# The last expert's second weights by output columns, with the next layer's low rank products, squares and sums unit by unit

### What does this kernel compute?

```python
xe = jax.vmap(lambda hb, ib: hb[ib])(h, idx)                 # 16 experts, 32 tokens each
hid = jax.nn.silu(jnp.einsum('becd,edf->becf', xe, w1)) * jnp.einsum('becd,edf->becf', xe, w3)
ye = jnp.einsum('becf,efd->becd', hid, w2) * gate[..., None]  # w2: 2048 x 1024 for each expert
xl_new = xl_new + gt2 * scatter(ye, idx)                      # rows added back
x = rmsnorm(xl_new, g_final)
# second block
h = rms_norm(x, g_in)
z = h @ w_in
cq, ckv, kpe, q_s, k_s, v_s, gate = split_cols(z, EVEN_SPLITS)   # 256 + 128 + 32 columns come first
q = rms_norm(cq, g_q_a) @ w_q_up
```

### What was edited?

The last expert's w2 is laid out anew on the host: each of its four units now holds all 2048 rows for 256 of the 1024 output columns. The low rank weights are loaded behind the first of these four units, no longer behind the last. For each unit u TensorE multiplies (`last_columns`), VectorE copies, two products scatter (`last_scatter`), VectorE adds pieces 2u and 2u+1, and ScalarE squares and scales them (`new_rows`); TensorE runs the low rank products of those pieces for both token tiles. The sums of squares of units 0 to 2 run behind the last scatter, those of unit 3 between the last low rank products of the two tiles. The scatter products are now full 128 row products in banks 4 and 5, and the low rank sums stand in banks 6 and 7.

```diff
--- before.py
+++ after.py
@@ -282,7 +282,11 @@
     for e_ in range(E):
         for n in ("w1", "w3", "w2"):
             for k in range(4):
-                k_ = 4 if n == "w2" else 2
+
+                last = e_ == E - 1 and n == "w2"
+                if last and k == 1:
+                    unit(("e", "a"), unit_rows("t_e_a", 8, 416), 8, 416, 6)
+                k_ = 16 if last else 4 if n == "w2" else 2
                 unit((n, e_, k), A["t_" + n][4 * e_ + k].rearrange("p (k w) -> p k w", k=k_), k_, SLOT // k_,
                      FIRST[n_u] if n_u < 11 else SLOTS[(n_u - 11) % NSLOT])
                 if n_u in (4, 5, 10):
@@ -295,7 +299,7 @@
 
     TURNS = (5, 6, 0, 1, 7, 3, 2)
     LATER = [(6, None), (0, 1), (7, 7), (3, 2)] + [(TURNS[2 * n % 7], TURNS[(2 * n + 1) % 7]) for n in range(len(later) - 4)]
-    for (key, w), (slot, hslot) in zip(later, LATER):
+    for (key, w), (slot, hslot) in zip(later[1:], LATER[1:]):
         k_ = 2 if key == ("qup",) else 8
         unit(key, unit_rows("t_" + "_".join(map(str, key)), k_, w), k_, w, slot, hslot, hoff=2048 if slot == hslot else 0)
         if key == ("qup",):
@@ -375,7 +379,7 @@
     EQ = [reg(7168 + 256 * i, 256) for i in range(2)]
     GT = [reg(7680 + 256 * i, 256) for i in range(2)]
     XE0 = reg(5632, 8, 32)
-    KORD = [4 * dh + c for c in range(4) for dh in range(2)]
+    YL = reg(6144, 1024)
     sqs = reg(8192, 4, 512)
     dg = reg(8192, 4, 128)
     sq4 = reg(10240, 256)
@@ -392,7 +396,7 @@
     def scattered(e_, k):
 
         if e_ == E - 1:
-            return ("sc", e_, KORD.index(k)), 0
+            return ("sc", e_, k), 0
         return ("sc", e_, k // 2), 256 * (k % 2)
 
     def extra(off, k):
@@ -1036,15 +1040,15 @@
 
         def scatter(e_):
 
-            for j in range(8 if e_ == E - 1 else 4):
-                banks.take(("sc", e_, j), (ALL6 if j < 6 else (j,)) if e_ == E - 1 else (4 + j,))
+            for j in range(4):
+                banks.take(("sc", e_, j), (4 + j,))
             pe.wait_ge(("gt", e_), out_of(("w2", e_)), *[banks.was[scattered(e_, k)[0]] for k in range(8)])
             for c in range(4):
                 for dh in range(2):
                     key, o = scattered(e_, 4 * dh + c)
                     m = pe.e.matmul(PS[:, banks.of[key], o:o + 256], YE[e_ % 2][64 * dh:64 * dh + 64, 128 * c:128 * c + 128],
                                     GT[e_ % 2][64 * dh:64 * dh + 64, :], start=True, stop=True)
-                m.then_inc(*pe.mark(("scat", e_, c), *([("scatter", e_)] if c == 3 else [])))
+            m.then_inc(*pe.mark(("scatter", e_)))
 
         for e_ in range(E):
             if e_ == 5:
@@ -1068,6 +1072,8 @@
             up("w3", e_, b3)
             pe.wait_ge(("hb", e_))
             transposes(pe, ("ht", e_), B4, [HB[e_ % 2][:, 128 * s:128 * s + 128] for s in range(4)])
+            if e_ == E - 1:
+                break
             b = banks.take(("w2", e_), B4)
             pe.wait_ge(banks.was["w2", e_], out_of(("ht", e_)))
             for j in range(4):
@@ -1081,32 +1087,73 @@
                 m.then_inc(*pe.mark(used(("w2", e_, j)), *([("w2", e_)] if j == 3 else [])))
             if e_ < 4:
                 gather(e_ + 1, B4)
-        scatter(E - 1)
+        def last_columns(u):
+
+            key = ("w2", E - 1, u)
+            b = banks.take(key, B4)
+            pe.wait_ge(banks.was[key], out_of(("ht", E - 1)), ("load", key))
+            for j in range(4):
+                for s in range(4):
+                    m = pe.e.matmul(PS[32 * s:32 * s + 32, b, 0:256], HT[(E - 1) % 2][:, 128 * s + 32 * j:128 * s + 32 * j + 32],
+                                    place[key][:, 4 * j + s, :], start=j == 0, stop=j == 3)
+            m.then_inc(*pe.mark(used(key), key))
+
+        def last_scatter(u):
+
+            for k in (2 * u, 2 * u + 1):
+                banks.take(("sc", E - 1, k), (4 + k % 2,))
+            for k in (2 * u, 2 * u + 1):
+                pe.wait_ge(("gt", E - 1), out_of(("w2", E - 1, u)), banks.was["sc", E - 1, k])
+                m = pe.e.matmul(PS[:, 4 + k % 2, 0:256], YL[:, 128 * k:128 * k + 128], GT[(E - 1) % 2], start=True, stop=True)
+            m.then_inc(*pe.mark(("scat", E - 1, u)))
 
         pe.stage("even")
-        def low_rank(i):
-
-            b = banks.take(("za", i), ALL6)
+        def low_rank(u, i):
+
+
+            for k in (2 * u, 2 * u + 1):
+                pe.wait_ge(("weighted", k), ("xa", E - 1, k))
+                m = pe.e.matmul(PS[:, OB[i], 0:416], XT[:, k, 128 * i:128 * i + 128], place["e", "a"][:, k, :], start=k == 0,
+                                stop=k == 7)
+            if u == 3:
+                m.then_inc(*pe.mark(("za", i), *([used(("e", "a"))] if i else [])))
+
+        def squares(u):
+
+            pe.wait_ge(("sqs", u), "gg")
+            for k in (2 * u, 2 * u + 1):
+                for i in range(2):
+                    m = pe.e.matmul(PS[:, banks.of["ss", i], 0:2], sqs[:, u, 256 * (k % 2) + 128 * i:256 * (k % 2) + 128 * i + 128],
+                                    gg[:, k, :], start=k == 0, stop=k == 7)
+            if u == 3:
+                m.then_inc(*pe.mark("ss"))
+
+        last_columns(0)
+        last_scatter(0)
+        for i in range(2):
+            banks.take(("za", i), (OB[i],))
+        for i in range(2):
             pe.wait_ge(banks.was["za", i])
-            for k in KORD:
-                pe.wait_ge(("weighted", k), ("xa", E - 1, k))
-                m = pe.e.matmul(PS[:, b, 0:416], XT[:, k, 128 * i:128 * i + 128], place["e", "a"][:, k, :], start=k == KORD[0],
-                                stop=k == KORD[-1])
-            m.then_inc(*pe.mark(("za", i), *([used(("e", "a"))] if i else [])))
-
-        low_rank(0)
-        for i in range(2):
-            banks.take(("ss", i), ALL6)
+            low_rank(0, i)
+        last_columns(1)
+        last_scatter(1)
+        for i in range(2):
+            low_rank(1, i)
+        last_columns(2)
+        last_scatter(2)
+        low_rank(2, 0)
+        last_columns(3)
+        low_rank(2, 1)
+        last_scatter(3)
+        for i in range(2):
+            banks.take(("ss", i), B4)
         for i in range(2):
             pe.wait_ge(banks.was["ss", i])
-        for k in KORD:
-            c, dh = k % 4, k // 4
-            pe.wait_ge(("sqs", c), "gg")
-            for i in range(2):
-                m = pe.e.matmul(PS[:, banks.of["ss", i], 0:2], sqs[:, c, 256 * dh + 128 * i:256 * dh + 128 * i + 128],
-                                gg[:, k, :], start=k == KORD[0], stop=k == KORD[-1])
-        m.then_inc(*pe.mark("ss"))
-        low_rank(1)
+        for u in range(3):
+            squares(u)
+        low_rank(3, 0)
+        squares(3)
+        low_rank(3, 1)
 
         def spread_rows(name, n):
 
@@ -1617,26 +1664,36 @@
                 *dve.mark(("gt", e_), out_of(("row", e_))))
             if e_:
                 dve.wait_ge(("scatter", e_ - 1))
-                for k in KORD:
+                for k in range(8):
                     add_rows(e_ - 1, k)
             dve.wait_ge(("w3", e_), out_of(("w1", e_)))
             dve.e.tensor_tensor(HB[m], PS[:, banks.of["w3", e_], :], HB[m], ALU.mult).then_inc(
                 *dve.mark(("hb", e_), out_of(("w3", e_))))
+            if e_ == E - 1:
+                break
             dve.wait_ge(("w2", e_))
             copy_out(dve, ("w2", e_), YE[m], PS[:, banks.of["w2", e_], :])
             if e_ < 4:
                 gathered(e_ + 1)
 
         dve.stage("even")
-        for c in range(4):
-            dve.wait_ge(("scat", E - 1, c), ("xa", E - 2, 7))
-            for k in (c, 4 + c):
+        def he_low(u):
+            for k in (2 * u, 2 * u + 1):
+                dve.wait_ge(("he hi", k), "gg", ("xa", E - 1, k))
+                dve.e.scalar_tensor_tensor(out=HE[1][:, k, :], in0=XT[:, k, :], scalar=gfe[:, k:k + 1],
+                                           in1=HE[0][:, k, :].bitcast(F32), op0=ALU.mult,
+                                           op1=ALU.subtract).then_inc(*dve.mark(("he", k)))
+
+        for u in range(4):
+            key = ("w2", E - 1, u)
+            dve.wait_ge(key, ("scatter", E - 2))
+            copy_out(dve, key, YL[:, 256 * u:256 * u + 256], PS[:, banks.of[key], 0:256])
+            if u:
+                he_low(u - 1)
+            dve.wait_ge(("scat", E - 1, u), ("xa", E - 2, 7))
+            for k in (2 * u, 2 * u + 1):
                 add_rows(E - 1, k)
-        for k in KORD:
-            dve.wait_ge(("he hi", k), "gg", ("xa", E - 1, k))
-            dve.e.scalar_tensor_tensor(out=HE[1][:, k, :], in0=XT[:, k, :], scalar=gfe[:, k:k + 1],
-                                       in1=HE[0][:, k, :].bitcast(F32), op0=ALU.mult,
-                                       op1=ALU.subtract).then_inc(*dve.mark(("he", k)))
+        he_low(3)
         lo_piece(dve, ("e", "qs"), 0)
         dve.wait_ge("ss")
         for i in range(2):
@@ -2092,16 +2149,22 @@
                 gathered(e_ + 1)
```

(25 more changed lines are left out.)

### Where does the old version spend its time?

One profiled execution on the slowest core, in us unless ns is written; L12 is line 12 of the kernel. 1 busy time (PEld: TensorE's weight loads), 2 busy tenths in 40 slices (PEclk: granted clock), 3 DMA queues, 4 the chain that ended last, 5 costly groups with the idle time before them and its releaser, 6 DMA issues.

```text
span 1348.5 us, 15199 instructions
## 1 busy us (share of the span) xinstructions
PE 985.2 (73%) x6607; PEld 498.3 (37%) x6607; DVE 400.4 (30%) x910; ACT 243.1 (18%) x489; POOL 94.4 (7%) x127
## 2 busy tenths in 40 slices
PE   5999987667666666556566665567666599999998
PEld 3765933212211111111111111112111188999876
DVE  4867412011011101101010110101011078785685
ACT  3535110000000000000000000000000076643463
POOL 1210000000020000000000000000000056400030
PEclk9999889887887878877778778877778799999999
DMA  9998989999999999999999999999999944253501
GB/s 397 381 391 321 369 348 428 427 428 428 426 428 428 428 428 427 427 428 428 428 429 429 427 428 426 428 428 427 428 427 429 424 165 159 113 183 131 188 1 48
DMA packets 35031, 482.47 MB, mean 358 GB/s; under 512 B 3858, under 2 KB 3860, under 8 KB 5780
## 3 DMA queue, kind: packets, MB, share of 16 engines
q1 hardware_dynamic: 34672, 480.97, 85.2%
q10 hardware_dynamic: 292, 0.53, 0.1%
HBM read 480.43 MB, written 1.05 MB: 357 GB/s over the span
## 4 chain that ended last, share of the span: by engine, by line
DMA 60%; PE 31%; DVE 7%; ACT 1%; issue 1%; POOL 0%; SPq 0%; POOLq 0%; DVEq 0%; ACTq 0%
DMA ring<-in_t_w 59%; PE PS L510 7%; PE PS L1032 5%; PE PS L498 4%; PE PS L487 2%; PE PS L1078 2%; PE PS L1265 2%; PE PS L699 2%; PE PS L802 1%; DVE RR L468 1%; PE PS L1093 1%; PE PS L824 1%; DVE S L612 1%; DVE S L646 1%; DMA KC<-in_consts 1%
## 5 line engine op out<-in xcount | busy, mean ns | idle before, releaser
L1032 PE MATMUL PS<-ring,S 128*32 128x512 f32 x2016 | 316.0, 761 | 206.7 <-DMA ring<-in_t_w 204.2
L1078 PE MATMUL PS<-ring,S 128*32 128x512 f32 x1008 | 173.1, 822 | 102.9 <-DMA ring<-in_t_w 94.8
L1032 PEld LDWEIGHTS PS<-ring,S 128*32 128x32 f32 x2016 | 62.7, 125 | 437.1 <-DMA ring<-in_t_w 316.8
L516 DVE COPY S<-PS 128x512 f32<-128x512 f32 (+2 forms) x47 | 32.1, 684 | 312.6 <-PE PS L1078 291.8
L1078 PEld LDWEIGHTS PS<-ring,S 128*32 128x32 f32 x1008 | 33.7, 131 | 226.3 <-DMA ring<-in_t_w 147.9
L510 PE MATMUL PS<-SR,RR 128*128 128x256 f32 x736 | 116.5, 281 | 0.0
L510 PEld LDWEIGHTS PS<-SR,RR 128*128 128x128 f32 x736 | 103.9, 188 | 0.9 <-issue 0.6
L1613 DVE TENSOR_SCALAR S<-PS,KC 128x256 f32<-128x256 f32 x16 | 7.7, 484 | 286.5 <-PE PS L1062 286.5
L2085 ACT ACTIVATE S<-PS 128x512 f32<-128x512 f32 x16 | 9.6, 597 | 444.0 <-PE PS L1032 444.0
L518 ACT ACTIVATE S<-PS 128x512 f32<-128x512 f32 (+2 forms) x50 | 28.2, 570 | 328.9 <-PE PS L487 327.6
L456 ACT ACTIVATE RR<-ring 128x1024 fp32r<-128x1024 f32 (+2 forms) x91 | 85.6, 1005 | 8.9 <-PE PS L510 8.9
(11 more groups left out here) (312 smaller groups left out, 1006.1 us busy)
## 6 DMA issues: line engine op xcount, KB each, us to landing
ring<-in_t_w SPq DMA_DIRECT2D x189, 2048.0 KB, 36.2
ring<-in_t_mod SPq DMA_DIRECT2D x12, 2048.0 KB, 12.4
ring<-in_t_out SPq DMA_DIRECT2D x6, 2048.0 KB, 8.2
S<-in_t_w SPq DMA_DIRECT2D x3, 2048.0 KB, 13.3
ring<-in_t_e_g SPq DMA_DIRECT2D x2, 2048.0 KB, 12.5
ring<-in_t_o_q SPq DMA_DIRECT2D x2, 2048.0 KB, 7.8
ring<-in_t_o_k SPq DMA_DIRECT2D x2, 2048.0 KB, 8.2
ring<-in_t_o_v SPq DMA_DIRECT2D x2, 2048.0 KB, 8.3
```

The source lines that it names most:

```text
L516: lane.e.tensor_copy(dst, src).then_inc(*lane.mark(out_of(key), *names))
L1032: m = pe.e.matmul(PS[32 * j:32 * j + 32, b, :], expert_rows(2 * k + kk, e_, e_ + 1), place[name, e_, k][:, kk, 512 * j:512 * j + 512], sta ...
L1078: m = pe.e.matmul(PS[q:q + 32, b, :], HT[e_ % 2][:, 128 * s + 32 * j:128 * s + 32 * j + 32], place["w2", e_, j][:, s, 512 * dh:512 * dh + ...
```

### What were the times without the change?

| | |
|---|---|
| time, median of three runs | 1350.01 us |
| the profiled execution: its time, its span | 1350.29 us, 1348.5 us |
| TensorE busy | 985.2 us (73%) |
| VectorE, ScalarE, GpSimd busy | 400.4, 243.1, 94.4 us |
| read from HBM | 480.43 MB, 357 GB/s over the span |
| chain that ended last | DMA 60%, TensorE 31%, VectorE 7% |

### What was expected?

The weights' stream was taken to set the pace up to the last w2 unit, TensorE after it. To 1350.01 us before came 0.5 us at full clock and 1 to 3 us for the clock: 1352.2 us, 8 in 10 within 1347.8 to 1356.0.

### Did it help?

Run time went up by 0.58%.

The kernel after takes 1357.81 us (1356.71 to 1361.21, five runs) against 1350.01 us before: a ratio of 1.0058, 95% interval 1.0047 to 1.0069, so 7.8 us slower. The profiled execution took 1356.71 us, its span is 1354.9 us.

The account below looks back on a forecast made before the run.

Parts of the forecast that it names:

- the term for the clock: On TensorE in the w2 units and before the diagonals: pauses, some 3.6 us standing, hold the clock down, costing 1 to 3 us.
- The reading of the order: In the w2 units: TensorE, taking all in order, needs 6.8 us per unit against 4.9 us between landings and falls behind.
- the landing: At w2's last unit: low rank weights loaded earlier move its landing 4 us later; as a rival theory, this is the loss.
- The order of TensorE's work: Rival theory, in the w2 units: the loss is TensorE waiting in turn for copy, scatter and addition in every unit.

### Why was the prediction right on the order of the work and wrong on what half clock costs?

The forecast was 1352.2 us, within 1347.8 to 1356.0 us 8 times in 10: 0.5 us lost at full clock, since TensorE takes up all the work in order and waits in every unit, and 1 to 3 us lost to half clock. Measured were 1357.81 us, outside that range.

- **The main cause.** The change is 7.8 us slower because it puts TensorE's stretches at half clock onto the path that sets the end. With TensorE kept busy by spare work in the first column unit and in the wait for the diagonals (of the reciprocal roots, which the next projections need), and with the squares as products of 32 columns instead of 2, the otherwise unchanged kernel took 1351.0 us where the changed kernel took 1357.81: 6.8 us back, at a granted clock of 1.00 (2.4 GHz) through the whole stretch. In the traces the saving lies in the two parts that had run at 0.55 and 0.82: the first unit, 13.9 to 9.6 us, and the work behind the wait for the diagonals, 15.0 to 12.6 us. The parts between take 22.4 and 4.9 us in both.
- **Why half clock costs here and not before.** In the kernel before TensorE waited for every load of w2: a unit took 1.92 to 3.30 us, and the next started 4.1 to 4.9 us behind its start, so slow units were paid from the wait. In the changed kernel no load stands in the chain behind the first unit, so each us lost in the first unit moves all that follows. The wait for the diagonals, in which TensorE stood idle for 3.5 us, is new as well: before, the second half of the low rank products ran there until the diagonals were ready.
- **The step of the prediction that failed** is the term for the clock: "Pauses also hold the clock down ...; I put 1 to 3 us on this." It measured 6.7 to 6.8 us: 2.4 us in the work behind the wait for the diagonals, which had been foreseen in kind (3.6 us of standing reckoned, 3.5 us measured), and 4.3 us in the first unit, which the sum had at full clock, since the first w2 unit ran in 1.92 us in the trace before. In the trace after, the first unit's products took 3.67 us against 1.91 us in the second unit at full clock, its scatter 2.09 against 1.15 us, its low rank products 4.64 against 3.03 us. With the end of the first unit expected 9.4 us behind its start, 13.8 us were measured. The trace before had shown both levels in the w2 units (1.00, 0.66, 0.58, 1.00), so one unit's 1.00 was no ground for the next execution.
- **The reading of the order held.** That TensorE falls behind the loads, unit by unit, was forecast. The third unit was expected 6.8 us behind the second and the last 5.4 us behind the third; they started 7.24 and 5.84 us behind. From the sums of squares to the diagonals 5.0 us were forecast, 4.9 us measured. So the forecast that the work taken ahead of the last unit is given back by waits stands: at full clock the changed kernel took 1351.0 us, 1.1 us more than the 1349.9 us of the kernel before in those runs (interval of the ratio 0.9997 to 1.0016, so not clear of no difference), where 0.5 us had been reckoned.
- **Not the landing.** Moving the low rank weights ahead in the kernel before, and nothing else, cost 5.1 us (1355.12 us), 4.2 us of it by its trace since there TensorE waits for the last unit. In the changed kernel the last unit's products start 8.8 us later than such a landing would allow, and the second unit's 5.5 us later (13.8 us behind the first, in that run 8.3), so TensorE does not wait for these loads.
- **The order of TensorE's work is at most a part of it.** Running the next unit's products ahead of the low rank products gave 1354.55 us, 3.3 us back; but its first unit was still at half clock and the loss was hidden in the wait for the second load. On top of the held clock the order gave nothing (1351.13 against 1351.0 us), but in the profiled execution of that run the second unit still ran below full clock (2.88 us for products that take 1.93), so what the order gives at full clock throughout is not shown.
- **What stays open.** The three parts of the held clock were not all run singly: spare work in the wait alone gave nothing (1357.78 us, the clock fell ahead of the wait instead), spare work in the first unit alone 2.2 us (1355.59 us, the clock fell behind the squares), and the wide squares were not run alone. How much the kernel before would gain from a held clock was not tried either; its second low rank products took 7.39 us at a mean clock of 0.77 where the first took 5.82 at 1.00, so the 1.1 us between the two kernels would be more, some 2.7 us by this estimate, if both clocks were held.

The Trainium skill, on its page "TensorE: Matmul & The Clock Gate" (section "What's actually happening"), says that the throttled state is the default and that activity releases the throttle, and that with one core at work the gate was only ever seen at half or at full. On the levels the traces agree: inside the first unit of the changed kernel the column products and the scatter read 0.50, the column products of the second unit 1.00, and the first unit's low rank products, 0.65, span a change. Being busy by the profile was not enough to keep the throttle released: with the wait for the diagonals filled, the clock fell to a mean of 0.62 in 9.00 us in which TensorE was busy throughout.

### What carries over to other kernels?

Before work is moved from a tail into a stretch that waits for loads, look at the clock of that stretch: while TensorE waits for loads, half clock can be free, and as soon as its work becomes the chain, each product there has the price of half clock. A single trace shows one pattern of the two levels; reckon the slow price too. Here the first w2 unit's products ran at half clock in three of the five profiled executions without spare work ahead of them. When one filled gap gives nothing, read the granted clock of the stretches around it before the theory is dropped: here the half clock had moved, and only holding it through the whole stretch showed the loss.

### What was not expected of the hardware?

- The squares are products of two columns behind full weight loads. With 32 columns they took the same time: the kernel after had

```profile
1088.91 2.74 PE L1126 MATMUL PS<-st,S 128*128 128x2 f32 x24
```

and the kernel with the clock held

```profile
1088.54 2.76 PE L1145 MATMUL PS<-st,S 128*128 128x32 f32 x24
```

so 0.114 and 0.115 us each, both at full clock. The Trainium skill, page "TensorE: Matmul & The Clock Gate", section "LDWEIGHTS (loading the stationary operand)", gives the columns of the weights over 1.2 as the ns of a load, an estimate of 107 ns for 128 columns; these rows agree with a load as the bound. At half clock, in the run with the wait for the diagonals filled, eight of the two-column products took 1.50 us, 0.19 us each.
- TensorE at work in every us of a stretch can still be at half clock: 9.00 us busy out of 9.00 at 0.62, right behind the two-column products, in the run with the pause filled. In that execution and in the one with only the first unit filled the clock fell behind them, and in the kernel before too (7.39 us at 0.77). In the kernel after it did not until the pause; with 32 columns and the pause filled it stayed at 1.00 there in both profiled executions. That the two columns are the reason is not shown.
- Spare 128x128 transposes of the identity in the waits were enough to hold the clock in the first unit: 1.00 instead of 0.55.
